# A weight ring of seven slots with the remainder written in place and the rounded part in quarters

**Trace summary.** One profiled execution on the slowest core, in us unless ns is written; L12 is line 12 of the kernel. 1 busy time (PEld: TensorE's weight loads), 2 busy tenths in 40 slices (PEclk: granted clock), 3 DMA queues, 4 the chain that ended last, 5 costly groups with the idle time before them and its releaser, 6 DMA issues. The chain is left out here.

```text
span 1619.3 us, 20206 instructions
## 1 busy us (share of the span) xinstructions
PE 1499.3 (93%) x7347; PEld 1256.1 (78%) x7347; DVE 1199.8 (74%) x1333; ACT 1002.8 (62%) x1244; POOL 18.2 (1%) x18
## 2 busy tenths in 40 slices
PE   6988799999774799999999999999999999999978
PEld 5987678888674688878878878878878878887857
DVE  4696544545346789889889889888978988988945
ACT  5664433433343567867767767677767776776745
POOL 0000000000003000000000000000000000000000
PEclk9999899999986799999999999999999999999998
DMA  6640665555024599989989989989989989999950
GB/s 189 205 130 27 246 221 177 187 201 177 19 78 157 186 339 368 347 309 365 344 324 373 340 309 370 366 300 362 364 317 345 369 314 331 372 343 329 373 205 27
DMA packets 201605, 433.53 MB, mean 268 GB/s; under 512 B 9180, under 2 KB 38988, under 8 KB 201424
## 3 DMA queue, kind: packets, MB, share of 16 engines
q1 hardware_dynamic: 201552, 432.82, 74.4%
HBM read 430.19 MB, written 2.62 MB: 267 GB/s over the span
## 5 line engine op out<-in xcount | busy, mean ns | idle before, releaser
L1307 DVE TENSOR_TENSOR w_lo<-raw,w_hi 128x1024 fp32r<-128x1024 f32 x756 | 878.1, 1224 | 86.6 <-ACT w_hi L1301 84.8
L1301 ACT CAST w_hi<-raw 128x1024 fp32r<-128x1024 f32 x756 | 736.0, 1049 | 90.8 <-PE ps L358 78.8
L356 PE MATMUL ps<-w_hi,x_hi 128*128 128x512 f32 x1120 | 450.9, 403 | 26.9 <-DVE hidT_lo L1362 18.4
L358 PE MATMUL ps<-w_hi,x_lo 128*128 128x512 f32 x1120 | 441.1, 394 | 0.0
L357 PE MATMUL ps<-w_lo,x_hi 128*128 128x512 f32 x1120 | 441.0, 394 | 0.0
L356 PEld LDWEIGHTS ps<-w_hi,x_hi 128*128 128x128 f32 x1120 | 213.2, 190 | 74.5 <-DVE w_lo L1307 21.8
L358 PEld LDWEIGHTS ps<-w_hi,x_lo 128*128 128x128 f32 x1120 | 213.2, 190 | 45.9
L357 PEld LDWEIGHTS ps<-w_lo,x_hi 128*128 128x128 f32 x1120 | 213.8, 191 | 44.6 <-issue 1.9
L356 PE MATMUL ps<-w_hi,hidT_hi 128*128 128x512 f32 x560 | 218.8, 391 | 3.0 <-DVE hidT_lo L1362 3.0
L358 PE MATMUL ps<-w_hi,hidT_lo 128*128 128x512 f32 x560 | 218.2, 390 | 0.0
L357 PE MATMUL ps<-w_lo,hidT_hi 128*128 128x512 f32 x560 | 217.9, 389 | 0.0
(11 more groups left out here) (279 smaller groups left out, 1259.6 us busy)
## 6 DMA issues: line engine op xcount, KB each, us to landing
raw<-in_w_up_m SPq DMA_DIRECT2D x56, 2048.0 KB, 9.9
raw<-in_w_gate_m SPq DMA_DIRECT2D x56, 2048.0 KB, 9.6
raw<-in_w_down_m SPq DMA_DIRECT2D x56, 2048.0 KB, 8.9
raw<-in_w_up_d SPq DMA_DIRECT2D x7, 2048.0 KB, 8.2
raw<-in_w_gate_d SPq DMA_DIRECT2D x7, 2048.0 KB, 9.1
raw<-in_w_down_d SPq DMA_DIRECT2D x7, 2048.0 KB, 7.9
mix_raw<-in_w_in_e SPq DMA_DIRECT2D x12, 1024.0 KB, 7.7
ple_raw<-in_w_ple_gate SPq DMA_DIRECT2D x8, 1024.0 KB, 7.5
```

The source lines that it names most:

```text
L356: e.matmul(dst, xh, wh, start=first, stop=False)
L358: return e.matmul(dst, xl, wh, start=False, stop=last)
L1301: e.copy(w_hi[slot(n)][:, c], raw[slot(n)][:, c]).then_inc(sem["split_hi"].sem, 1)
L1307: e.tensor_tensor(w_lo[slot(n)][:, c], raw[slot(n)][:, c], w_hi[slot(n)][:, c].bitcast(F32), ALU.subtract).then_inc(sem["split_lo"].sem, 1)
```

**Starting point.**

| | before |
|---|---|
| median of three runs | 1617.21 us |
| span of the profiled execution | 1619.3 us |
| TensorE matmul, busy | 1499.3 us (93%) |
| TensorE weight load, busy | 1256.1 us (78%) |
| VectorE, busy | 1199.8 us (74%) |
| ScalarE, busy | 1002.8 us (62%) |
| w_lo, one quarter, VectorE | 1224 ns, x756 |
| w_hi, one quarter, ScalarE | 1049 ns, x756 |
| TensorE idle before L356 with w_hi and x_hi | 26.9 us, of it 18.4 us released by VectorE hidT_lo (L1362) |
| DMA queue q1 | 432.82 MB, 74.4% of 16 engines' span |

**Reference program.**

```python
def swiglu(y, wg, wu, wd):
    return (jax.nn.silu(y @ wg) * (y @ wu)) @ wd

def moe(y, w_router, b_router, wg, wu, wd):
    logits = (y @ w_router).astype(jnp.float32) + b_router.astype(jnp.float32)
    top_v, top_i = lax.top_k(logits, TOP_K_EXPERTS)
    gates = jax.nn.softmax(top_v, axis=-1)
    combine = jnp.sum(jax.nn.one_hot(top_i, N_EXPERTS, dtype=jnp.float32) * gates[..., None], axis=-2)
    out = jnp.zeros_like(y)
    for e in range(N_EXPERTS):
        out = out + combine[..., e:e + 1].astype(y.dtype) * swiglu(y, wg[e], wu[e], wd[e])
    return out

def reference(...):
    h = x
    for i in range(DEPTH):
        y = rmsnorm(h, norm_mix[i])
        ...                              # i = 0: attention mixer and dense swiglu
        ...                              # i = 1: pool mixer and moe
        gate = jax.nn.sigmoid(rmsnorm(h, norm_ple[i]) @ w_ple_gate[i])
        h = h + (p[i] @ w_ple[i]) * gate
    return h
```

**Modification.** The area of nine units is laid out anew. There are seven raw slots of a whole unit; `w_lo` has the same address as its raw slot, so the remainder overwrites the raw words. `w_hi` has seven slots of a quarter unit. A raw slot is loaded again, and a `w_hi` quarter made again, when TensorE has used what was there (semaphore `used`, counted in quarters). ScalarE and VectorE work in quarters, and silu, hidden and the split of its transpose stand after the third quarter of a unit. In the dense SwiGLU both token tiles take a quarter before the next one. `prefetch` issues seven loads instead of three ahead of the dense SwiGLU, and five instead of three ahead of the experts; the last two of the experts' first seven are issued in the router's block. In the router's block ScalarE makes seven quarters instead of twelve.

```diff
-RING = 3
+RING = 7
 QUARTERS = 4
-assert N_UNITS % RING == 0
+HI_RING = 7
+AHEAD = 2
+POOL_PREFETCH = 5
...
     raw = [place(f"raw{s}", (P, UNIT), offset=ring_raw + s * UNIT_B) for s in range(RING)]
-    w_hi = [place(f"w_hi{s}", (P, UNIT), F32R, offset=ring_split + 2 * s * UNIT_B) for s in range(RING)]
-    w_lo = [place(f"w_lo{s}", (P, UNIT), F32R, offset=ring_split + (2 * s + 1) * UNIT_B) for s in range(RING)]
+    w_lo = [place(f"w_lo{s}", (P, UNIT), F32R, offset=ring_raw + s * UNIT_B) for s in range(RING)]
+    w_hi = [place(f"w_hi{s}", (P, QUARTER), F32R, offset=ring_hi + s * QUARTER * 4) for s in range(HI_RING)]
...
                 if n >= RING:
-                    e.wait_ge(sem["split_lo"].sem, sem["split_lo"].at(split_lo_at(i, n - RING)))
+                    e.wait_ge(sem["used"].sem, sem["used"].at(quarter_at(i, n - RING)))
...
+        def split_hi(e, i, n, q):
+
+            if q == 0:
+                landed = sem[f"raw{slot(n)}"]
+                e.wait_ge(landed.sem, landed.at(i * (16 * N_UNITS // RING) + 16 * (n // RING + 1)))
+            if n * QUARTERS + q >= HI_RING:
+                e.wait_ge(sem["used"].sem, sem["used"].at(quarter_at(i, n, q) - HI_RING))
+            c = slice(q * QUARTER, (q + 1) * QUARTER)
+            e.copy(hi_slot(n, q)[:, :], raw[slot(n)][:, c]).then_inc(sem["split_hi"].sem, 1)
...
+        early = range(RING if moe is None else POOL_PREFETCH)
+
         def prefetch(e):
-            load_units(e, 0, range(RING))
+            load_units(e, 0, early)
...
             def sync(e):
-                load_units(e, 0, range(RING, RING + 1))
+                load_units(e, 0, range(len(early), RING))
...
-                for n in range(RING, N_UNITS + RING):
...
+                for n in range(AHEAD, N_UNITS + AHEAD):
+                    for q in range(QUARTERS):
+                        if n < N_UNITS or not last:
+                            split_hi(e, i, n, q)
+                        if q == QUARTERS - 2:
+                            if n in hidden_after:
+                                silu(e, i, hidden_after[n])
+                            if n in transposed_after:
+                                hiddenT_hi(e, i, transposed_after[n])
...
-            begin_experts.scalar(e, 0)
+            begin_experts.scalar(e, 0, QUARTERS)
             e.wait_ge(sig("gap").sem, sig("gap").at(1))
             e.activation(sc[:, :, 1], sc[:, :, 0], ACT.Exp).then_inc(sig("gap_exp").sem, 1)
-            for n in range(1, RING):
-                begin_experts.scalar(e, n)
+            begin_experts.scalar(e, QUARTERS, HI_RING)
```

More of the change, by code:

```diff
@@ L57 @@
 AT = {u: n for n, u in enumerate(UNITS)}
-RING = 3
+RING = 7
 QUARTERS = 4
-assert N_UNITS % RING == 0
+HI_RING = 7
+AHEAD = 2
+POOL_PREFETCH = 5
+assert N_UNITS % RING == 0 and N_UNITS * QUARTERS % HI_RING == 0
 class Signal:
@@ L169, in build @@
     UNIT_B = UNIT * 4
-    ring_raw = region(RING * UNIT_B)
-    ring_split = region(2 * RING * UNIT_B)
+    QUARTER = UNIT // QUARTERS
+    arena, arena_n = region(9 * UNIT_B), 9 * UNIT_B
+    ring_raw, ring_hi = arena, arena + RING * UNIT_B
     raw = [place(f"raw{s}", (P, UNIT), offset=ring_raw + s * UNIT_B) for s in range(RING)]
-    w_hi = [place(f"w_hi{s}", (P, UNIT), F32R, offset=ring_split + 2 * s * UNIT_B) for s in range(RING)]
-    w_lo = [place(f"w_lo{s}", (P, UNIT), F32R, offset=ring_split + (2 * s + 1) * UNIT_B) for s in range(RING)]
-    arena, arena_n = ring_raw, 3 * RING * UNIT_B
+    w_lo = [place(f"w_lo{s}", (P, UNIT), F32R, offset=ring_raw + s * UNIT_B) for s in range(RING)]
+    w_hi = [place(f"w_hi{s}", (P, QUARTER), F32R, offset=ring_hi + s * QUARTER * 4) for s in range(HI_RING)]
+    assert ring_hi + HI_RING * QUARTER * 4 <= arena + arena_n
     ps = nc.alloc_psum_tensor("ps", (P, 8, 512), F32)
@@ L1107, in embed @@
         tag = f"ple{layer}"
-        ws = Stream(tag, 5, ring_raw, 2, ring_split)
+        split_at = ring_raw + 3 * UNIT_B
+        ws = Stream(tag, 5, ring_raw, 2, split_at)
         ws.shape[0] = (2, D)
-        t5 = inside(ring_split + 4 * LIN * 4, 2 * RING * UNIT_B - 4 * LIN * 4)
+        t5 = inside(split_at + 4 * LIN * 4, 4 * UNIT_B - 4 * LIN * 4)
         p_in = t5(f"p_in_{tag}", (P, T, PLE))
@@ L1248, in swiglu @@
         bU, bG, bZ = ([0, 1], [2, 3], [4, 6]) if moe is None else ([0], [1], [2])
-        names = ["raw0", "raw1", "raw2", "split_hi", "split_lo", "unit_used", "silu", "hid", "hid_T", "hidT_hi",
+        names = [f"raw{s}" for s in range(RING)] + ["split_hi", "split_lo", "used", "silu", "hid", "hid_T", "hidT_hi",
                  "hidT_lo", "acc_out", "load_due"]
@@ L1261, in swiglu, with quarter_at, hi_slot @@
         transposed_after = {AT[("G", c)] + 3: c for c in range(CH)}
-        def split_lo_at(i, n, q=QUARTERS - 1):
+        def quarter_at(i, n, q=QUARTERS - 1):
             return i * Q + n * QUARTERS + q + 1
-        def unit_used_at(i, n):
-            return i * N_UNITS + RING + n + 1
+        def hi_slot(n, q):
+            return w_hi[(n * QUARTERS + q) % HI_RING]
         def chunk_at(i, c, t=None):
@@ L1290, in load_units, with split_lo @@
                 if n >= RING:
-                    e.wait_ge(sem["split_lo"].sem, sem["split_lo"].at(split_lo_at(i, n - RING)))
+                    e.wait_ge(sem["used"].sem, sem["used"].at(quarter_at(i, n - RING)))
                     e.sem_inc(sem["load_due"].sem, 1)
                 e.dma_start(dst, src).then_inc(sem[f"raw{slot(n)}"].sem, 16)
[L1295 to L1308, removed]
+        def split_hi(e, i, n, q):
[6 more added lines that the diff above has]
+            e.copy(hi_slot(n, q)[:, :], raw[slot(n)][:, c]).then_inc(sem["split_hi"].sem, 1)
+        def split_lo(e, i, n, q):
+            c = slice(q * QUARTER, (q + 1) * QUARTER)
+            e.wait_ge(sem["split_hi"].sem, sem["split_hi"].at(quarter_at(i, n, q)))
+            e.tensor_tensor(w_lo[slot(n)][:, c], raw[slot(n)][:, c], hi_slot(n, q)[:, :].bitcast(F32),
+                            ALU.subtract).then_inc(sem["split_lo"].sem, 1)
         def unit_product(e, i, n):
@@ L1319, in unit_product @@
                     e.wait_ge(sem["acc_out"].sem, sem["acc_out"].at(i + 1))
[L1320 to L1326, removed]
+            for q in range(QUARTERS):
+                e.wait_ge(sem["split_lo"].sem, sem["split_lo"].at(quarter_at(i, n, q)))
+                wh, wl = hi_slot(n, q), w_lo[slot(n)]
+                for m in range(2):
+                    k = 2 * q + m
+                    hi_cols, lo_cols = slice(m * 512, (m + 1) * 512), slice(k * 512, (k + 1) * 512)
+                    for t in range(tiles):
                         if kind == "D":
                             ins = three_passes(e, ps[:, bZ[t] + m, :], hidT_hi[t][:, q, :], hidT_lo[t][:, q, :],
-                                               wh[:, cols_], wl[:, cols_], c == 0 and q == 0, c == CH - 1 and q == QUARTERS - 1)
+                                               wh[:, hi_cols], wl[:, lo_cols], c == 0 and q == 0, c == CH - 1 and q == QUARTERS - 1)
                         else:
-                            k = 2 * q + m
                             ins = three_passes(e, ps[:, (bU if kind == "U" else bG)[t], :],
                                                x_hi[:, k, t * P:(t + 1) * P], x_lo[:, k, t * P:(t + 1) * P],
-                                               wh[:, cols_], wl[:, cols_], k == 0, k == KD - 1)
-            ins.then_inc(sem["unit_used"].sem, 1)
+                                               wh[:, hi_cols], wl[:, lo_cols], k == 0, k == KD - 1)
+                ins.then_inc(sem["used"].sem, 1)
         def transpose_hidden(e, i, c):
@@ L1344, in silu @@
         def silu(e, i, c):
-            e.wait_ge(sem["unit_used"].sem, sem["unit_used"].at(unit_used_at(i, AT[("G", c)])))
+            e.wait_ge(sem["used"].sem, sem["used"].at(quarter_at(i, AT[("G", c)])))
             for t in range(tiles):
@@ L1380, in transpose_back, with leave @@
             ins.then_inc(sem["back_T"].sem, 1)
-        def leave(e, i):
-            e.wait_ge(sem["unit_used"].sem, sem["unit_used"].at(unit_used_at(i, -1)))
+        def leave(e, i, after=None):
+            if after is not None:
+                e.wait_ge(sem["used"].sem, sem["used"].at(quarter_at(after, N_UNITS - 1)))
             e.copy(slot_out[:, :].rearrange("p (n c) -> p n c", n=2), ps[:, 2:4, :]).then_inc(sem["acc_out"].sem, 1)
@@ L1429, in run, with scalar, vector @@
             turn(0 if moe is None else N_EXP - 1, True)
+        early = range(RING if moe is None else POOL_PREFETCH)
         def prefetch(e):
-            load_units(e, 0, range(RING))
+            load_units(e, 0, early)
         class begin:
             def sync(e):
-                load_units(e, 0, range(RING, RING + 1))
[L1440 to L1447, removed]
+                load_units(e, 0, range(len(early), RING))
+            def scalar(e, first_quarter, end):
+                for quarter in range(first_quarter, end):
```

(64 more changed lines are left out.)

**Outcome.** Run time went up by 2.6%.

The changed kernel takes 1660.46 us (median; 1658.92 to 1662.88) where the kernel before took 1618.6 us when timed beside it: a ratio of 1.0258 with a 95% interval of 1.0242 to 1.0275, 41.9 us slower. All runs that are compared are undisturbed ones.

A forecast was written before the change was run, and what follows sets the result against it. The prediction took TensorE to bound both SwiGLU stages and summed 1617 + 16 + 11 + 3 - 2 = 1645 us, lowered to 1643 us for possibly faster transfers; range 1621 to 1654 us.

The forecast's parts named there:

- TensorE sets the pace, and deeper raw slots hide nothing: Both SwiGLU stages: TensorE is the bottleneck, its only regular expert wait, 18.4 us, is not for weights; seven slots gain hardly anything.
- SyncE's issues hold the end of the prefetching blocks: Blocks ahead of dense SwiGLU and pool mixer: each further 2 MB load holds SyncE about 5.7 us; 16 and 11 us lost.
- The router's block ends 2 us earlier: Router's block: with three ScalarE roundings instead of eight at its end, it ends 2 us earlier.
- The finer order costs 0.3 us for each of nine bodies: SwiGLU bodies: a 1.05 us rounding ahead of silu and hidT_hi may lengthen the chain; 0.3 us each, 3 us in all.
- the discount for faster transfers: Prefetch loads: transfers may run somewhat faster than 370 GB/s while undisturbed, so the sum of 1645 us was lowered to 1643 us.

**Why the prediction was right in its direction and too small.**

**TensorE sets the pace, and deeper raw slots hide nothing: held, as far as was tested.** The prediction had put TensorE's regular wait in the experts at 18.4 us; that is the figure of the whole kernel, and between 600 and 1560 us it is 14.7 us in seven waits, all for hidT_lo, the low part of the transposed hidden values. No regular wait there is for a weight. With both losses of the change taken out, the kernel with the new ring takes 1614.41 us against 1618.91 us, and the waits are the same ones, 2.16 us each. Of the 4.5 us that it gains, nothing is traced to the deeper slots: the trace has 2.2 us less from the router's start to the first expert matmul, where fewer roundings are made, and 3.2 us less in the experts, where the lower clock stands in four places instead of six. That the deeper slots have no part in this lower number was not tested.

**SyncE's issues hold the end of the prefetching blocks: held, and it is the main cause of the measured outcome.** The prediction had read, from a third issue that took 3.00 and 5.08 us, that every further load costs about one transfer, and had put 16 us on the block ahead of the dense SwiGLU and 11 us on the one ahead of the pool mixer. The changed kernel's trace has 15.8 and 11.4 us, 27.2 of the 38.4 us by which the two traces differ. With three loads ahead instead of seven and five, the rest issued in the next block, both blocks return to 10.1 and 11.5 us and the kernel falls from 1660.46 to 1637.92 us. That is 22.5 us and not 27: the experts of that kernel took 3.3 us longer, with the lower clock in two places more, and the rest lies in smaller differences between other stages. The Trainium skill (DMA: Bandwidth & Descriptors, Rules for kernel authors) advises to issue a DMA early, compute, and wait on its semaphore late. These traces bear that out only as long as the issuing engine can return: here an early issue held SyncE for 3.1 to 7.8 us, and the block's end held everybody else.

**The router's block ends 2 us earlier: held.** ScalarE makes three roundings behind the exponential there instead of eight, and the block takes 17.06 instead of 18.70 us, 1.6 us less. Another 1.2 us, which the prediction had not named, came from the gather behind it, whose matmuls took 5.32 instead of 6.55 us.

**The finer order costs 0.3 us for each of nine bodies: this step failed.** The term of 3 us measured 15.6 us in the trace, 6.0 us in the dense body and 9.6 us in the experts. The prediction had seen the rounding that now stands ahead of silu, but had priced it as if the work beside silu still covered most of it. It no longer did. In an expert, silu began 2.55 us after the start of the scatter instead of 0.68 us, as 1.04 us of rounding and 1.28 us of table load now came behind the end of G0 (the first gate unit), where the table load had run ahead of it. The scatter of the expert before, 3.59 us of matmuls, no longer covered silu and the product, and U1 (the second up unit) began 0.97 us later; with the wait ahead of G1 grown from 2.16 to 2.63 us, seven experts took 1.15 to 1.18 us more between G0 and G1 and the last 0.87 us, 9.0 us in all. In the dense body no scatter covers the chain: the wait ahead of U1 went from 2.0 to 4.4 us and the one ahead of G1 from 1.6 to 2.7 us. With silu and its companions moved ahead of the third quarter, and ring and prefetch left as changed, the waits returned to their old values (2.0 us in the dense body, 2.16 us ahead of G1) and the kernel fell from 1660.46 to 1641.85 us. That is 18.6 us where 3 us had been allowed, and it is most of the error of the forecast: 1643 us was said, 1660.46 us measured, and with 15.6 instead of 3 in the sum it would have been 1656 us. Of the 5 us that are left, 2 us are the discount for faster transfers, which did not come (the two blocks cost 27.2 us, and 27 us had been said), and 1.6 us are that the kernel before took 1618.6 us when timed beside the changed one, and not 1617 us.

Part of these 18.6 us is the clock. In one expert of the changed kernel, behind a wait of 2.63 us ahead of G1, the matmuls took 0.63 us each instead of 0.39 us, which is the lower granted clock. In the five traces such a stretch followed 14 of 16 waits of 2.56 to 2.64 us (silu behind the rounding), 13 of 21 waits of about 2.16 us (silu ahead of it) and none of three waits of 1.7 us. Comparing the traces of the changed kernel and of the one with silu moved ahead, the lower clock accounts for about 7 us of what was given back, 4 us in the experts and 3 us in the dense body. The prediction had no term for that.

The table load itself measures 1283 ns before, and in the changed kernel alike. The Trainium skill (ScalarE: Activation LUTs, What ACT_TABLE_LOAD costs) has the same 1283 ns and adds a drain of about 1380 ns, 2.66 us for a switch. The measurement decides against the second part here: in the changed kernel the load began 0.02 us after the rounding ended (971.48 to 971.50 us), and silu began 1.29 us after the load's start.

**What to carry to other kernels.**

Count the bytes that a stage issues ahead, not only the room that they need: when the issuing engine belongs to a block with a barrier at its end, put there only as many loads as its queue takes at once, and the others in the next block, where the engine can wait beside the work. When a helper engine goes from whole units to quarters, check each chain that hands a result back to the bottleneck engine: an operation released by the same event as the chain's first link must stand behind the chain, and a table load must be able to run ahead of that event. A change that costs 42 us can hold two separate losses around a core that costs nothing; cutting both timelines at the same events finds them in one table.

**What the runs showed of the hardware.**

- SyncE's issue of a 2 MB load ahead of the dense SwiGLU took 0.4 and 0.6 us for the first two, and 3.0 to 3.1 us for the third. Ahead of the pool mixer, with 1.5 MB of the mixer's loads in front, the first took 0.5 us, the second 1.6 to 2.4 us and the third 4.9 to 5.9 us. In the changed kernel each further one in these two blocks took 3.1 to 7.8 us (mean of four ahead of the dense SwiGLU: 5.4 us), which is about the time of one transfer at the 370 GB/s of full stretches (2.1 MB in 5.7 us). In the router's block of the kernel with three loads ahead, three issues returned within 0.6 us each and the fourth took 8.33 us.
- VectorE writing its result over its own input took 1228 ns against 1224 ns with a separate output, 128 x 1024 f32, mean of 756.
- The granted clock of TensorE fell behind waits of 2.2 to 2.6 us in some experts and not in others of the same execution: five times in the kernel before, which also began its expert stage at the lower clock, six times after the change, eight times with three loads ahead, four times with silu first, at about 1.6 us each (3.3 us for two more, 3.2 us for two fewer). Kernels that differ by less than a few microseconds here need this count beside their waits.
